# A hybrid two-layer decoder on one core: routing logits computed router-stationary and transposed back, attention heads issued in joined runs, and a new order at the beginning and end

## The diff under test

It has five parts. (1) At layer 0, unit 0, the split of unit 4 is put ahead of the squares, which are spread over two units. (2) Retention head 0 moves from unit 24 to unit 25, into bank 4, beside head 1. (3) Sliding-window values are issued for four heads at once, after units 12, 16, 20 and 24 instead of two at each even unit from 10 on; `pT_sb1` has four buffers, `mixed_hi` and `mixed_lo` follow in twos; head 0's scores are issued in the middle of unit 7, and its soft-max stands ahead of the weight split of unit 8. (4) The router's columns rest in PE (64 of them, from a copy `router_wide`), the 256 tokens move; the 8x256 result is copied to SBUF, transposed back by two PE transposes and copied again. The unread products go from 9 and 5 to 4, 14 and 7. (5) The final norm works on pieces of 128x512, with one piece scaled on ACT, and is stored in four DMAs.

```diff
-        R_BANK = (7, 7, 7, 6, 7, 6, 7, 6)
-        RET_AT = {24: (0,), 25: (1,), 26: (2, 3), 27: (4, 5), 28: (6, 7)}
+        R_BANK = (4, 7, 7, 6, 7, 6, 7, 6)
+        RET_AT = {25: (0, 1), 26: (2, 3), 27: (4, 5), 28: (6, 7)}
...
-                if d + 3 < L0_UNITS:
+                if d + 3 < L0_UNITS and d != 1:
                     l0_hi(act, d + 3)
                 if d == 0:
-                    sums_of_squares(act, 0, False)
+                    l0_hi(act, 4)
+                    sums_of_squares(act, 0, False, (0,))
+                if d == 1:
+                    sums_of_squares(act, 0, False, (1,))
+                if d == 2:
                     act.wait_ge(rstd_done, 1)
...
-                if i:
-                    pe.wait_ge(ret_decayed, {1: 2, 2: 4, 3: 2}.get(i, 2 * i - 2))
+                if i == 0:
+                    pe.wait_ge(nm_done, MLA_H)
+                if i > 1:
+                    pe.wait_ge(ret_decayed, {2: 4, 3: 2}.get(i, 2 * i - 2))
...
             def turned_copy(i):
                 n = MLA_H + i
                 act.wait_ge(pT_banked, n + 1)
-                act.wait_ge(pv_done, n - 1)
-                nc.scalar.activation(pT_sb1[i % 2], pt_bank(i), ACT.Copy).then_inc(pT_done, 1)
+                act.wait_ge(pv_done, n - 3)
+                nc.scalar.activation(pT_sb1[i % 4], pt_bank(i), ACT.Copy).then_inc(pT_done, 1)
...
-                if d % 2 and 11 <= d <= 25:
-                    mixed_hi((d - 11) // 2)
+                if d in (13, 17, 21, 25):
+                    mixed_hi((d - 13) // 2)
+                if d == 25:
+                    mixed_hi(7)
...
-                if swa_at(d, 1) is not None and d < 21:
+                if swa_at(d, 1) is not None and 8 < d < 21:
                     exponentials(swa_at(d, 1))
+                if d in (13, 17, 21):
+                    mixed_hi((d - 13) // 2 + 1)
...
             def mixed_lo(k):
-                dve.wait_ge(mixT_hi_done, KM + k + 1)
+                dve.wait_ge(mixT_hi_done, KM + (k | 1 if k < 8 else k) + 1)
...
-                if swa_at(d, 1) is not None and d < 22:
+                if swa_at(d, 1) is not None and 8 < d < 22:
                     normalised(swa_at(d, 1))
+                if d in (13, 17, 21):
+                    mixed_lo((d - 13) // 2)
+                    mixed_lo((d - 13) // 2 + 1)
...
+                    if (d, kk) == (7, 1):
+                        pe.wait_ge(cT_dve, 2)
+                        scores(0)
...
-                if swa_at(d, 3) is not None and d % 2 == 0:
-                    values(swa_at(d, 3))
+                if d in (12, 16, 20, 24):
+                    values(d - 12)
+                    values(d - 10)
...
-                    for tb in range(TB):
-                        ins = nc.tensor.matmul(pb[4][:, tb * NE:tb * NE + NE], xT32[:, xT32_at[k], tb * P:tb * P + P],
-                                               router_sb[:, k, :], start=(k, tb) == (0, 0), stop=k == KD - 1,
-                                               skip_group_check=True)
+                    ins = nc.tensor.matmul(pb[4][0:64, 0:256], router_wide[:, NE * k:NE * k + 64], xT32[:, xT32_at[k], :],
+                                           start=k == 0, stop=k == KD - 1)
...
-            unread_products(9)
+            unread_products(4)
+            pe.wait_ge(logits_copied, 1)
+            for tb in range(TB):
+                ins = nc.tensor.transpose(pb[4][:, 256 + tb * NE:256 + tb * NE + NE], lgT[0:NE, tb * P:tb * P + P],
+                                          const("ident")[0:NE, 0:NE])
+            ins.then_inc(logits_turned, 1)
+            unread_products(14)
...
-            unread_products(5)
+            unread_products(7)
...
-            vs(nc.vector.tensor_copy(lg, pb[4][:, 0:16]))
+            nc.vector.tensor_copy(lgT[0:NE, :], pb[4][0:NE, 0:256]).then_inc(logits_copied, 1)
+            dve.wait_ge(logits_turned, 1)
+            vs(nc.vector.tensor_copy(lg, pb[4][:, 256:272]))
...
             for tb in range(TB):
+                act.wait_ge(sc_done, 4 * part + 5 + tb)
+                nc.scalar.activation(squares[:, tb, :], h[:, tb, 0:512], ACT.Square,
+                                     accum_out=ss_left[:, tb:tb + 1]).then_inc(left_sq, 1)
...
+            dve.wait_ge(left_sq, 2)
+            nc.vector.tensor_tensor(squares[:, 4, :], h[:, 1, right], fgain[:, right], ALU.mult).then_inc(gained, 1)
+            inverse_root(0)
+            scaled(0, left)
+            inverse_root(1)
+            scaled(0, right)
+            scaled(1, left)
...
+            sp.wait_ge(xn_done, 1)
+            store(0, 0)
+            sp.wait_ge(xn_done, 2)
+            store(0, 1)
+            sp.wait_ge(act_scaled, 1)
+            store(1, 1)
+            sp.wait_ge(xn_done, 3)
+            store(1, 0)
+            sp.wait_ge(out_done, 64)
```

More of the change, by code:

```diff
@@ L166, in trunk @@
         pT_sb1 = [place(f"pT_sb1{i}", [P, 384], at=L1_AT + 24576 + 1536 * i) for i in range(2)]
+        pT_sb1 += [place(f"pT_sb1{i + 2}", [P, 384], at=L1_AT + 37376 + 1536 * i) for i in range(2)]
         bv1 = place("bv1", [P, TB, 512], at=L1_AT + 27648)
@@ L178, in trunk @@
         hT_lo = [place(f"hT_lo{i}", [P, 4, P], F32R, at=(ARENA + 6144, XT_AT + 6144)[i]) for i in range(2)]
-        squares = place("squares", [P, D], at=XT_AT)
+        squares = place("squares", [P, 5, 512], at=XT_AT)
         g_moe_row = place("g_moe_row", [P, D], at=XT_AT + 12288)
@@ L234, in trunk @@
         y_left, zero_set = sem("y_left"), sem("zero_set")
+        left_sq, left_mean, gained, act_scaled = (sem(n) for n in ("left_sq", "left_mean", "gained", "act_scaled"))
         sq_done, rms_done, rstd_done, xn_done, xT_banked, xT_hi_done, xT_done, h_done = (
@@ L330, in lo_unit, with sums_of_squares @@
                                     ALU.subtract).then_inc(split_ready, 1)
-        def sums_of_squares(act, use, by_block):
-            for tb in range(TB):
+        def sums_of_squares(act, use, by_block, blocks=range(TB)):
+            for tb in blocks:
                 if use:
@@ L1211, in l1_dve @@
                     softplus([1])
-                if d % 2 and 11 <= d <= 25:
-                    mixed_lo((d - 11) // 2)
+                if d == 25:
+                    mixed_lo(6)
+                    mixed_lo(7)
                 if d % 2 and 25 <= d <= 31:
@@ L1223, in l1_dve @@
                     normalised(15)
+                if d == 8:
+                    normalised(0)
                 if d in (22, 23):
@@ L1341, in values @@
                 pe.wait_ge(pT_done, MLA_H + i + 2)
-                if i:
+                if i and i % 4 == 0:
                     pe.wait_ge(mixT_done, KM + i // 2)
                 g = slice((i // 8) * HD, (i // 8) * HD + HD)
-                pair_out(SWA_BANK, [[sv1[:, tb, g] for tb in range(TB)]] * 2, pT_sb1).then_inc(pv_done, 2)
+                pair_out(SWA_BANK, [[sv1[:, tb, g] for tb in range(TB)]] * 2, pT_sb1[i % 4:i % 4 + 2],
+                         (i % 4) // 2 * 256).then_inc(pv_done, 2)
             def z_scores(j):
@@ L2239, in route_act @@
             act.wait_ge(z_banked, SB_H)
+            act.wait_ge(router_in, 16)
+            for a, n in ((0, KD), (64, KD - 1)):
+                nc.scalar.activation(router_wide[:, a:a + NE * n], router_sb[:, 0:n, :].rearrange("p k e -> p (k e)"),
+                                     ACT.Copy).then_inc(router_set, 1)
             for dst, name in ((strict_r, "strict"), (ones_r, "ones")):
@@ L2380, in last_root @@
             for tb in range(TB):
+                act.wait_ge(sc_done, 4 * part + 5 + tb)
+                nc.scalar.activation(squares[:, tb, :], h[:, tb, 0:512], ACT.Square,
+                                     accum_out=ss_left[:, tb:tb + 1]).then_inc(left_sq, 1)
+            for tb in range(TB):
+                act.wait_ge(left_sq, tb + 1)
+                nc.scalar.activation(eps_left[:, tb:tb + 1], ss_left[:, tb:tb + 1], ACT.Identity,
+                                     bias=const("eps", 0, 1), scale=1.0 / D).then_inc(left_mean, 1)
@@ L2385, in last_root, with inverse_root, scaled @@
                                      scale=1.0 / D).then_inc(rms_done, 1)
+            act.wait_ge(gained, 1)
+            act.wait_ge(rstd_done, 6)
+            nc.scalar.activation(xn[:, 1, 512:D], squares[:, 4, :], ACT.Copy, scale=rstd[:, 1:2]).then_inc(act_scaled, 1)
         def last_norm(dve):
-            dve.wait_ge(gain_in, 16)
-            for tb in range(TB):
+            def inverse_root(tb):
                 dve.wait_ge(rms_done, 4 + tb + 1)
                 nc.vector.reciprocal(rstd[:, tb:tb + 1], rms[:, tb:tb + 1]).then_inc(rstd_done, 1)
+            def scaled(tb, w):
@@ L2489, in _, with store @@
             overflow(sp, moe_sp, moe_sp(sp, 0))
-            for tb in range(TB):
-                sp.wait_ge(xn_done, tb + 1)
-                sp.dma_start(out[0, tb * P:tb * P + P, :], xn[:, tb, :]).then_inc(out_done, 16)
```

(6 more changed lines are left out.)

40 lines of the change are left out of this document (26 added, 14 removed).

## What the kernel has to compute

```python
# layer 0
h = h + mixer_mla_retention(rmsnorm(h))      # 8 latent-attention heads, 8 retention heads, one output projection
h = h + swiglu(rmsnorm(h))                   # d_ff 3584
# layer 1
h = h + mixer_swa_stickbreak(rmsnorm(h))     # 16 sliding-window heads with sinks, 8 stick-breaking heads
h = h + moe(rmsnorm(h))                      # top 2 of 8 experts, d_ff 3584
return rmsnorm(h)

def moe(xf):
    logits = (xf @ router).astype(float32)   # [256, 1024] @ [1024, 8]
    top_logits, top_idx = lax.top_k(logits, 2)
    gates = softmax(top_logits)
    ...                                      # each token's two experts: (silu(x@wg) * (x@wu)) @ wd, weighted sum
```

## Baseline

| | |
|---|---|
| median of 3 runs | 1516.37 us (1515.61 to 1517.12) |
| the profiled execution's own time | 1517.4 us |
| its span, first to last instruction | 1515.5 us |
| PE busy | 1501.0 us, 99% |
| DVE, ACT busy | 1263.5 us (83%), 1098.7 us (72%) |
| mean granted clock of TensorE | 0.994 |

### One profiled run, no edit

The page is one execution under the profiler, slowest core; times in us unless marked ns, Lnnn a source line. Parts: engine busy times, 40 slices in busy tenths (PEclk is TensorE's granted clock), DMA queues, the critical chain, the costliest instruction groups (busy, mean ns, idle before and its releaser), DMA issues.

```text
span 1515.5 us, 22215 instructions
## 1 busy us (share of the span) xinstructions
PE 1501.0 (99%) x7294; PEld 1238.4 (82%) x7294; DVE 1263.5 (83%) x1557; ACT 1098.7 (72%) x1388; POOL 25.8 (2%) x25
## 2 busy tenths in 40 slices
PE   9999999999999999999999999999999999999997
PEld 7778888888877788888888888888888888888885
DVE  5578676666677779999999999999999999999997
ACT  6565555555567757888888788888788788788886
POOL 0000000000000000000000000000000000000000
PEclk9999999999999989999999999999999999999998
DMA  9533374555545459999999999999999999999970
GB/s 339 192 113 128 142 257 167 209 205 195 190 171 178 142 206 398 413 403 394 388 372 386 380 378 376 379 388 368 380 392 367 381 393 360 386 391 358 412 271 30
DMA packets 193224, 454.00 MB, mean 300 GB/s; under 512 B 8176, under 2 KB 12144, under 8 KB 192912
## 3 DMA queue, kind: packets, MB, share of 16 engines
q1 hardware_dynamic: 190560, 443.72, 78.1%
q0 software_dynamic: 2608, 9.57, 2.3%
HBM read 447.37 MB, written 5.90 MB: 299 GB/s over the span
## 4 chain that ended last, share of the span: by engine, by line
PE 97%; DVE 2%; ACT 1%; issue 0%; DVEq 0%; ACTq 0%
PE bank L316 26%; PE bank L318 26%; PE bank L317 26%; PE bank L1515 6%; PE bank L1518 3%; PE bank L2046 1%; PE bank L386 1%; PE bank L818 1%; PE bank L1336 0%; PE bank L1490 0%; PE bank L1327 0%; PE bank L807 0%; PE bank L1811 0%; PE bank L372 0%; DVE w_lo L329 0%; PE bank L2162 0%
## 5 line engine op out<-in xcount | busy, mean ns | idle before, releaser
L329 DVE TENSOR_TENSOR w_lo<-ring_low,w_hi 128x1024 fp32r<-128x1024 f32 (+2 forms) x442 | 532.1, 1216 | 86.8 <-ACT w_hi L325 58.5
L325 ACT ACTIVATE w_hi<-ring_low 128x1024 fp32r<-128x1024 f32 (+2 forms) x442 | 465.5, 1055 | 133.4 <-PE bank L318 126.1
L329 DVE TENSOR_TENSOR w_lo<-ring,w_hi 128x1024 fp32r<-128x1024 f32 x330 | 397.1, 1222 | 35.3 <-ACT w_hi L325 12.4
L325 ACT ACTIVATE w_hi<-ring 128x1024 fp32r<-128x1024 f32 x328 | 346.5, 1061 | 81.0 <-PE bank L318 81.0
L316 PE MATMUL bank<-w_hi,xe_hi 128*128 128x512 f32 x888 | 350.3, 395 | 0.0
L318 PE MATMUL bank<-w_hi,xe_lo 128*128 128x512 f32 x888 | 346.1, 390 | 0.0
L317 PE MATMUL bank<-w_lo,xe_hi 128*128 128x512 f32 x888 | 345.5, 389 | 0.0
L318 PEld LDWEIGHTS bank<-w_hi,xe_lo 128*128 128x128 f32 x888 | 166.7, 188 | 35.4
L317 PEld LDWEIGHTS bank<-w_lo,xe_hi 128*128 128x128 f32 x888 | 166.9, 188 | 33.1
L316 PEld LDWEIGHTS bank<-w_hi,xe_hi 128*128 128x128 f32 x888 | 166.8, 188 | 33.0
L316 PE MATMUL bank<-w_hi,hT_hi 128*128 128x512 f32 x448 | 175.8, 392 | 0.0
(11 more groups left out here) (335 smaller groups left out, 1673.2 us busy)
## 6 DMA issues: line engine op xcount, KB each, us to landing
ring<-m_gate_dram SPq DMA_DIRECT2D x72, 1024.0 KB, 5.4
ring_low<-m_down_dram SPq DMA_DIRECT2D x72, 1024.0 KB, 6.2
ring<-m_up_dram SPq DMA_DIRECT2D x56, 1024.0 KB, 5.4
ring_low<-m_up_dram SPq DMA_DIRECT2D x56, 1024.0 KB, 6.4
ring_low<-m_gate_dram SPq DMA_DIRECT2D x40, 1024.0 KB, 5.7
ring<-m_down_dram SPq DMA_DIRECT2D x40, 1024.0 KB, 6.3
ring_low<-f_gate_dram SPq DMA_DIRECT2D x14, 1024.0 KB, 5.1
ring_low<-f_up_dram SPq DMA_DIRECT2D x14, 1024.0 KB, 6.1
```

The costliest lines, as they stand in the source:

```text
L325: nc.scalar.activation(w_hi[:, buf, 0:width], src, ACT.Copy).then_inc(hi_ready, 1)
L329: nc.vector.tensor_tensor(w_lo[:, buf, 0:width], src, f32(w_hi[:, buf, 0:width]), ALU.subtract).then_inc(split_ready, 1)
```

## Forecast, written ahead of the run

The prediction took PE, holding 97% of the chain of waits, to bound the kernel. Its terms summed to +1.55 us on the median of 1516.37, giving 1517.9 us, with a range of 1514.2 to 1522.4.

## Timing with the edit

New time over old: 1.0018, so close to no change.

The changed kernel takes 1519.51 us in the median of 18 runs (1518.95 to 1521.35), the kernel before 1516.49 (1515.61 to 1518.00). The ratio is 1.0018, 95% interval 1.0012 to 1.0024: slower by 3.0 us, where +1.5 was forecast. The profiled execution of the changed kernel is the slowest of its 18: its own time is 1521.35, its span 1519.6, 4.0 more than before's.

What follows compares the result with a forecast made beforehand.

Steps and rivals of the forecast that it cites:

- the half case: Heads: unit 22 waits, but the joins elsewhere are free; 1515.2 us, chance 0.09.
- the clock rival: Routing part: the clock falls there all the same; sum +6, 1522.4 us, chance 0.18.
- Beginning: Layer 0, unit 4: splitting it ahead of the squares removes PE's wait; -0.7 us (0 to -0.8).
- retention head 0: Layer 0: head 0 beside head 1 is nearly free and saves a change of shape; -1.0 us (-0.85 to -1.05).
- Head 0's scores: Layer 1, unit 8: scores in mid-unit and soft-max before the split start the transposes earlier; -0.4 us (0 to -0.5).
- Values in joined runs: Units 10, 14, 18: PE waits for probabilities; longer runs elsewhere add time; +1.8 us (-0.9 to +1.9).
- Unit 22: Units 21 and 22: DVE waits for mixed_hi(5) behind ACT's split, delaying turn(14); +3.0 us (0 to +3.2).
- The clock in that wait: Behind unit 22's wait: the clock falls while PE stands 3.7 us; +1.2 us (bounds 0 and +1.6).
- Third run: Unit 24 gets a third run of values; +0.65 us.
- Logits: Routing part: the way back takes what the new products give; 0 us (-0.4 to +0.4).
- The routing clock: Routing part: with 256-column products the clock stays at 1.00; -2.4 us (-2.9 to 0).
- End: Final norm and stores: last DMA half as large, issued 0.1 to 0.3 later; -0.6 us (+0.3 to -1.2).

Runs made afterwards that it cites:

- heads in twos: The changed kernel with the sliding-window values back in runs of two heads, all else kept: 1512.12 us.
- the six products in between: The kernel before, with its eight-column logits and one unread 128x256 product after each of the last six blocks: 1517.86 us.
- the one with the old logits: The changed kernel with the routing part of the kernel before: 1520.48 us.
- all heads first: The changed kernel with mixed_hi(5) early, heads 0 to 12's soft-max ahead of the weight split, mixed_lo(4) and (5) behind head 14's normalised: 1518.62 us.
- heads in twos again: The changed kernel with sliding-window values in runs of two heads, timed again on the chip of the last runs: 1512.38 us.

## Afterwards

### Why the prediction was right, and where it was off

The median lies in the range, and each mechanism is there except that of the end; the sum was 1.5 us too low. The range, 1514.2 to 1522.4, is wide enough to hold the half case and the better part of the clock rival too, so it is the gaps in the profile, not the median, that tell them apart. One thing was in no term: the clock that fell at 8.40 cost the profiled execution 1.5 us. That execution has a mean granted clock of 0.996, 13 of the 18 runs have 0.997, so the median probably is without it. By its own steps:

- *Beginning* (-0.7) and *retention head 0* (-1.0): measured -0.8 and -1.0 in the profile, and together in a kernel of their own.
- *Head 0's scores* (-0.4): -0.4.
- *Values in joined runs* (+1.8): +1.9. Each wait was read as 0.8 and is 0.70. That the run's own time was hidden under a path through ACT and DVE, so that taking it away saves nothing and adding it elsewhere costs 0.65, is what the heads in twos confirm: no wait, and 7.4 us less.
- *Unit 22* (+3.0): +2.9, and the releaser is the one that the order named. Moving it took 2.85 us of the wait away. The rule on strictly ordered queues, cited there from the Trainium skill, "TensorE: Matmul & The Clock Gate", agrees: DVE stood 2.78 us in front of work that was ready.
- *The clock in that wait* (+1.2, bounds 0 and 1.6): 1.65. The value should have been the upper bound; the row behind the hedge towards nothing was of a wait of 1.5 us, less than half as long.
- *Third run* (+0.65): +0.65.
- *Logits* (0): the second copy starts at 554.30; less the 6.45 by which PE was late by then that is 547.85, against 547.75, so +0.1.
- *The routing clock* (-2.4): this is the term that was mis-sized. In the profile it gave 2.2; in the median of the kernel with it alone, 1.4. The prediction took the one profiled execution, which was 0.9 us above its median, as the typical one; before's fall lasts 10.24 us in some executions and 6.83 in others, and the three runs of before then at hand, from 1515.61 to 1517.12, held the hint (all 18 span 2.4 us).
- *End* (-0.6): about -0.8 over the profiles, -0.3 in this one, though for another reason than the size of the last store.

So the forecast was short by about 1.0 us in the routing clock and 0.5 in the clock behind unit 22. The rivals: the clock didn't fall in the routing part in any of nine profiles with the new logits; the heads did wait.

The version with all of the change but the joined runs is the best one found: 1512.1 and 1512.4 us, 4.4 to 4.7 under before.

### What to carry to other kernels

Two results with one wait between them must be looked at as a pair on every engine: a subtraction that waits for the later of two copies stands in front of everything behind it, and here one copy in the wrong place cost 4.4 us, 1.6 to 1.8 of it through the clock. Before work is gathered into longer runs, ask what its old place was hiding: where the partner engines' path is as long as PE's own, the time comes back as a wait. And before a gain is sized by one profile, compare that execution's own time with the spread of the runs: a clock that falls for different lengths makes the profile one draw of several.

### What was not expected of the hardware

- With the old logits the clock was at 0.50 for 10.24 us in three profiles (one of them with the six products in between) and for 6.83 in two. The long falls began in the middle of the eight-column products (at 545.30 in before, where the last 24 began at 543.88), the short ones just behind them (at 546.61 with unread products running from 546.49, and at 545.13 with these from 544.33). The kernel with the heads in twos, whose profiles show no fall until the end, has 15 of its 17 runs within 0.9 us (1511.8 to 1512.7); the one with the old logits spreads over 2.8.
- In two of fourteen profiles the clock fell early, at 8.40 us near the end of PE's wait for the input and at 9.30 us, 0.6 us behind it. In the first it cost 1.5 us. PE had stood 2.2 us in one of them and 1.9 in the other, and in another kernel's profile (all heads first) it stood 2.2 us without a fall. Both profiled runs are the slowest of their kernels. Where a kernel's times form two groups, as with the heads in twos again (1513.7 against 1512.0 to 1512.7), the upper one lies about 1.5 us above the lower; that this fall is behind it fits, and is not shown.
- One SP issue of a store took up to 1.20 us where the first takes 0.37, whether three or four were issued, and the end of the kernel depended on it only a little.
